# A two-block decoder kernel on one core: a regrouped recurrence solve, a padded gate, an earlier z, halved routing products and attention spread between projections

### Which function is being tuned?

```python
# first block
x = x + 0.5 * swiglu(rms_norm(x), ...)                      # ffn1
proj = rms_norm(x) @ w_in                                   # mix_in
gates = sigmoid(proj[..., aw + rs:] + gate_bias)            # gate_a, gate_r
y_attn = dilated_attention(proj[..., :aw]) @ attn_w_up
# RWKV: per head a 64x64 state, over 256 steps
state = state * w_t + (state @ a_t) b_t^T + v_t k_t^T ;  y_t = state @ r_t
y_rwkv = ((yn + bonus) * (sigmoid(zg) @ g2)) @ w_out        # z @ rwkv_out; zg has 160 columns
x = x + (gates[:D] * y_attn + gates[D:] * y_rwkv) @ w_o     # mix_out
x = x + 0.5 * swiglu(rms_norm(x), ...)                      # ffn2
# second block
x = x + retention(rms_norm(x))                              # ret
x = x + hier_moe(rms_norm(x))                               # moe 0: 4 groups of 4 experts, router first
k, v = split(rms_norm(x, kv_norm) @ w_kv) ;  k = rotary(k)
q = rotary(rms_norm(x, attn_norm) @ w_q)
x = x + softmax(mask(q k^T / sqrt(128))) v @ w_o            # moba: 8 heads of 128, 256 tokens, causal
x = x + hier_moe(rms_norm(x))                               # moe 1
out = rms_norm(x)
```

### Which lines change?

Five places change, and nothing else.

1. The solve has 18 stages. Stage 1 holds only the near products, written for two lanes at a time, 2 the wide product, 3 the scores for two lanes at a time, 4 to 7 the inverse, 8 and 9 state and values, 10 to 12 all powers, 13 to 16 all updates, 17 and 18 outputs and state. In chunk 0, stages 8 and 18 have no product. The waits are renumbered; a stage that nobody reads gives no signal.
2. The gate's second tile is used with 128 rows (the hidden columns beyond 32 are padding), and DVE splits all three hidden tiles with two operations instead of four.
3. In mix_out ACT copies the high part of z in four pieces after every second tile of gate_r, and DVE makes three of the low parts before the bias of gate_r.
4. The routing products at L1244 and L1350 are written as two halves of 64 output rows.
5. MoBA's norm uses the banks `acc`, so that k (into `wk`) may start when the first x_low are there. The attention goes by whole heads (8 instead of 16), and its steps stand between the projections of q and the tiles of moba_out.

```diff
+            return acc if name == "moba" else wk
...
-        STAGES = 14
-        BY_DVE, BY_ACT = (1, 2, 4, 5, 6, 8, 10, 12, 13), (3, 4, 5, 6, 7, 9, 11, 14)
+        STAGES = 18
+        SIGNALLED = (2, 3, 4, 5, 6, 7, 9, 10, 11, 12, 13, 14, 15, 16, 18)
+        BY_DVE, BY_ACT = (2, 3, 5, 6, 7, 13, 14, 15, 16), (4, 5, 6, 9, 10, 11, 12, 18)
...
-            everyone = range(4)
+            everyone = (0, 1, 2, 3)
             if g:
                 return [(st, everyone) for st in range(1, STAGES + 1)]
-            return [(st, lanes) for lanes in ((0, 1), (2, 3)) for st in (1, 2, 3, 4)] + \
-                [(st, everyone) for st in range(5, STAGES + 1)]
+            return [(st, lanes) for lanes in ((0, 1), (2, 3)) for st in range(1, 6)] + \
+                [(st, everyone) for st in range(6, STAGES + 1)]
...
-                        for rows, t, xt in ((slice(0, P), t_g, LORA_TILE + 1), (slice(0, 32), t_g2, LORA_TILE + 2)):
+                        for rows, t, xt in ((slice(0, P), t_g, LORA_TILE + 1), (slice(0, P), t_g2, LORA_TILE + 2)):
...
+                    dve_by, act_by = {
+                        1: (0, 0), 2: (0, 0), 3: (0, 0), 4: (2, 0), 5: (3, 4), 6: (5, 5), 7: (6, 6), 8: (3, 6), 9: (3, 6),
+                        10: (7, 9), 11: (0, 10), 12: (0, 11), 13: (7, 9), 14: (13, 10), 15: (14, 11), 16: (15, 12),
+                        17: (16, 12), 18: (16, 12)}[st]
...
+                def near_products(g, lanes):
+                    for which in range(2):
+                        for s in (0, 64):
+                            for i in lanes:
+                                p, rows, c, ts, hc = unit(g, i)
+                                keys, decayed = B8[rows, p, c * P + s:c * P + s + 64], AR[rows, 2 * p + c, 0, s:s + 64]
+                                l, r = ((keys, decayed), (decayed, keys))[which]
+                                mm(acc[i][s:s + 64, which * 64:which * 64 + 64], l, r)
+                def score_products(g, lanes):
+                    for i in lanes:
+                        p, rows, c, ts, hc = unit(g, i)
+                        mm(wk[i][:, 0:256], KD8[rows, p, ts], AR[rows, 2 * p + c].rearrange("p s t -> p (s t)"))
+                    for i in lanes:
+                        p, rows, c, ts, hc = unit(g, i)
+                        mm(wk[i][:, 256:384], B8[rows, p, ts], AR[rows, 2 * p + c, 1, :]).then_inc(lane_pe[i], 1)
...
+                    if st == 8:
+                        return halves(a[:, 256:320], decayed_a, state[rows, p, :], stop=False)
+                    if st == 9:
+                        return halves(a[:, 256:320], KA[i], Vtok[:, c, hc], start=(c == 0))
+                    if st == 10:
+                        mm(a[:, 0:P], whole, LO[i])
+                        return mm(a[:, P:2 * P], LO[i], whole)
+                    if st == 11:
+                        mm(a[:, 0:P], n_, nT)
+                        return mm(a[:, P:2 * P], nT, n_)
+                    if st == 12:
+                        return mm(a[:, 0:P], n2, n2T)
+                    if st == 13:
+                        return halves(b[:, 0:64], whole, Wl[i])
+                    if st == 14:
+                        return halves(b[:, 0:64], nT, Ul[i])
+                    if st == 15:
+                        return halves(b[:, 0:64], n2T, Ul[i])
+                    if st == 16:
+                        return halves(b[:, 0:64], N4T[i], Ul[i])
+                    if st == 17:
+                        halves(a[:, 0:64], KR[i], Vtok[:, c, hc], stop=False)
+                        last = halves(a[:, 0:64], BR[i], Ul[i], start=False, stop=(c == 0))
+                        if c == 0:
+                            mm(b[rows, 0:64], BKtok[:, 1, hc], Vtok[:, c, hc], stop=False)
+                            last = mm(b[rows, 0:64], BKtok[:, 0, hc], Ul[i], start=False)
+                        return last
+                    return halves(a[:, 0:64], decayed_r, state[rows, p, :], start=False)
...
+                        if st == 8 and g < 4 or st == 18 and g < 4:
+                            continue
+                        for together in ([lanes[n:n + 2] for n in range(0, len(lanes), 2)] if st in (1, 3)
+                                         else [(i,) for i in lanes]):
+                            for i in together:
+                                before(g, st, i)
...
-                        mm = pe.matmul(acc[tok][:, 0:ROUTE], xT[:, k, tok * P:tok * P + P],
-                                       route_w[:, k * ROUTE:k * ROUTE + ROUTE], start=(k == 0), stop=(k == KT - 1))
+                        for s in (0, 64):
+                            mm = pe.matmul(acc[tok][s:s + 64, 0:ROUTE], xT[:, k, tok * P + s:tok * P + s + 64],
+                                           route_w[:, k * ROUTE:k * ROUTE + ROUTE], start=(k == 0), stop=(k == KT - 1))
...
-                        mm = pe.matmul(acc[3][:, b * PER_GROUP:(b + 1) * PER_GROUP], slots[:, tok, b, :],
-                                       combine[:, tok, :], start=(tok == 0), stop=(tok == NT - 1))
+                        for s in (0, 64):
+                            mm = pe.matmul(acc[3][s:s + 64, b * PER_GROUP:(b + 1) * PER_GROUP], slots[:, tok, b, s:s + 64],
+                                           combine[:, tok, :], start=(tok == 0), stop=(tok == NT - 1))
...
             def s_moba():
                 norm("moba")
+                rope("moba_k", 2 * START["moba_k"], 4, 0, "moba_swap", before_x("moba"))
                 pe.wait_ge(x_low_ready, before_x("moba") + 2 * KT)
-                rope("moba_k", 2 * START["moba_k"], 4, 0, "moba_swap")
                 accumulate("moba_v", START["moba_v"], 4)
-                rope("moba_q", 2 * START["moba_q"], 4, KT, "moba_swap")
-                pe.wait_ge(rope_done, 14)
...
+                query(0)
+                query(1)
+                query(2)
+                swapped(0)
+                query(3)
                 pe.wait_ge(acc_read, 4 * (ACC["moba_v"] + 1))
-                attention(moba)
-                accumulate("moba_out", START["moba_out"], 4)
+                scores(0)
+                scores(1)
+                query(4)
+                swapped(1)
+                turn(0)
+                query(5)
+                heads(0)
+                turn(1)
+                scores(2)
+                scores(3)
+                query(6)
+                swapped(2)
+                heads(1)
+                turn(2)
+                query(7)
+                heads(2)
+                turn(3)
+                swapped(3)
+                heads(3)
+                scores(4)
+                scores(5)
...
+                accumulate("moba_out", START["moba_out"], 4,
+                           between={0: out_of(3), 1: lambda: turn(4), 2: after_one, 3: after_two, 4: after_three,
+                                    5: after_four, 6: after_five, 7: out_of(7)})
...
-                used(2 * START["attn_up"])
-                split_to(2 * START["attn_up"] + AHEAD)
                 act.wait_ge(z_done, 1)
                 for b in range(4):
+                    used(2 * START["gate_r"] + 2 * b + 2)
                     nc.scalar.activation(x_high[:, 2 * b:2 * b + 2, :], zT[:, 2 * b:2 * b + 2, :], ACT.Copy)\
                         .then_inc(z_high, 1)
+                split_to(2 * START["attn_up"] + AHEAD)
...
-                    for rows, f0, f1 in ((P, 0, 2), (32, 2, 3)):
-                        high = x_high[0:rows, LORA_TILE + f0:LORA_TILE + f1, :]
-                        op(nc.vector.tensor_copy(high, zlora[0:rows, f0:f1, :]))
-                        ins = TT(x_low[0:rows, LORA_TILE + f0:LORA_TILE + f1, :], zlora[0:rows, f0:f1, :],
-                                 high.bitcast(F32), ALU.subtract)
+                    high = x_high[:, LORA_TILE:LORA_TILE + 3, :]
+                    op(nc.vector.tensor_copy(high, zlora))
+                    ins = TT(x_low[:, LORA_TILE:LORA_TILE + 3, :], zlora, high.bitcast(F32), ALU.subtract)
...
-                biased(1, "gate_r", gate_r)
                 for b in range(4):
+                    if b == 3:
+                        biased(1, "gate_r", gate_r)
...
+                query(0)
+                masked(0)
+                masked(1)
+                normalised(0)
+                query(1)
+                normalised(1)
+                evacuate(0)
+                masked(2)
+                masked(3)
+                normalised(2)
+                query(2)
+                evacuate(1)
+                normalised(3)
+                evacuate(2)
+                query(3)
+                evacuate(3)
+                masked(4)
+                masked(5)
+                normalised(4)
+                normalised(5)
+                evacuate(4)
+                masked(6)
+                evacuate(5)
...
```

469 lines of the change are left out of this document (239 added, 230 removed).

### What did one profiled run look like?

One profiled execution on the slowest core, in us unless ns is written; L12 is line 12 of the kernel. 1 busy time (PEld: TensorE's weight loads), 2 busy tenths in 40 slices (PEclk: granted clock), 3 DMA queues, 4 the chain that ended last, 5 costly groups with the idle time before them and its releaser, 6 DMA issues.

```text
span 2057.3 us, 32977 instructions
## 1 busy us (share of the span) xinstructions
PE 1970.1 (96%) x12900; PEld 1692.0 (82%) x12900; DVE 1172.6 (57%) x1637; ACT 1138.8 (55%) x1540; POOL 774.9 (38%) x348
## 2 busy tenths in 40 slices
PE   7999989999997999999999999999989899999997
PEld 7999978888886899989787888888777688888886
DVE  2222664865454222264215888888754378888887
...
GB/s 237 184 186 184 159 113 136 118 28 3 3 103 163 175 188 183 184 144 184 144 183 242 352 348 327 353 334 332 222 123 144 87 242 353 339 333 348 337 342 117
DMA packets 59313, 425.68 MB, mean 207 GB/s; under 512 B 6576, under 2 KB 7088, under 8 KB 8112
## 3 DMA queue, kind: packets, MB, share of 16 engines
...
...
HBM read 422.79 MB, written 1.05 MB: 206 GB/s over the span
## 4 chain that ended last, share of the span: by engine, by line
PE 91%; DVE 5%; ACT 2%; issue 1%; POOL 1%; DMA 0%; SPq 0%; POOLq 0%; DVEq 0%; ACTq 0%
PE ps L716 22%; PE ps L742 18%; PE ps L1319 11%; PE ps L1041 8%; PE ps L1278 7%; PE ps L1280 7%; PE ps L1279 7%; PE ps L1266 2%; PE ps L1333 2%; PE ps L1301 1%; PE ps L762 1%; POOL w_low L673 1%; PE ps L911 1%; PE ps L816 1%; PE ps L1244 0%
## 5 line engine op out<-in xcount | busy, mean ns | idle before, releaser
L673 POOL TENSOR_TENSOR w_low<-ring,w_high 128x1024 fp32r<-128x1024 f32 x312 | 764.2, 2457 | 727.6 <-ACT w_high L1412 726.7
L1412 ACT ACTIVATE w_high<-ring 128x1024 fp32r<-128x1024 f32 x480 | 504.5, 1060 | 504.6 <-PE ps L742 226.4
L2401 DVE TENSOR_TENSOR w_low<-arena,w_high 128x1024 fp32r<-128x1024 f32 x312 | 373.6, 1223 | 49.3 <-ACT w_high L1412 46.0
L716 PE MATMUL ps<-x_high,w_high 128*128 128x256 f32 x1272 | 366.3, 288 | 11.9 <-DVE x_low L1886 11.9
L1412 ACT ACTIVATE w_high<-arena 128x1024 fp32r<-128x1024 f32 x312 | 323.7, 1060 | 67.3 <-PE ps L1280 50.5
L716 PE MATMUL ps<-x_low,w_high 128*128 128x256 f32 x1272 | 360.6, 284 | 0.0
L716 PE MATMUL ps<-x_high,w_low 128*128 128x256 f32 x1272 | 360.5, 283 | 0.0
L1278 PE MATMUL ps<-w_high,x_high 128*128 128x512 f32 x640 | 256.7, 401 | 2.8 <-DVE x_low L2483 2.8
L716 PEld LDWEIGHTS ps<-x_high,w_high 128*128 128x128 f32 x1272 | 244.6, 192 | 16.3 <-issue 8.2
L1280 PE MATMUL ps<-w_high,x_low 128*128 128x512 f32 x640 | 249.6, 390 | 0.0
L1279 PE MATMUL ps<-w_low,x_high 128*128 128x512 f32 x640 | 248.9, 389 | 0.0
...
## 6 DMA issues: line engine op xcount, KB each, us to landing
...
```

The lines of the kernel that those rows point to most:

```text
L673: nc.gpsimd.tensor_tensor(w_low[:, t % AHEAD, :], slot(SLOT[t // 2])[:, t % 2 * TW:t % 2 * TW + TW], w_high[:, t % AHEAD, :].bitcast(F32), ...
L716: mm = pe.matmul(dst, wp[rows, t % AHEAD, w], xp[rows, x0 + k, :], start=(k == 0 and n == 0), stop=(k == k_tiles - 1 and n == 2))
L1412: nc.scalar.activation(w_high[:, t % AHEAD, :], slot(SLOT[c])[:, t % 2 * TW:t % 2 * TW + TW], ACT.Copy)\
L2401: nc.vector.tensor_tensor(w_low[:, t % AHEAD, :], slot(SLOT[c])[:, t % 2 * TW:t % 2 * TW + TW], w_high[:, t % AHEAD, :].bitcast(F32), ALU. ...
```

### How long did it take before?

| | |
|---|---|
| median of 3 executions | 2059.59 us (2055.01 to 2064.23) |
| the profiled execution | 2059.2 us, its span 2057.3 us |
| busy: PE, DVE, ACT, POOL | 1970.1 (96%), 1172.6, 1138.8, 774.9 us |
| solve (L1041) | from 420.4 to 580.4 us |
| moe 0: routing at L1244 | begins at 1102.68 us |
| MoBA: first x_low of the norm, first matmul of moba_out | 1498.48 and 1623.24 us |
| moe 1: routing at L1244 | begins at 1654.38 us |

### Did it help?

Change in run time: -3.6%.

The changed kernel takes 1985.37 us (median of 4 executions, 1983.22 to 1987.99) against 2060.49 for the kernel before: a ratio of 0.9638 (95% interval 0.9611 to 0.9665), 75 us less. The forecast was 1993, 1979 to 2013, with 66 us of gain. The profiled execution took 1987.25, its span is 1985.4.

A forecast was written before the change was run, and what follows sets the result against it. The prediction took TensorE (PE), carrying 91% of the span, to bound the kernel. Solve 18, gate 7, early z 8.5, routing 6.5 and MoBA 26 sum to 66 us off 2059.2, giving 1993, range 1979 to 2013.

The forecast's parts named there:

- the rival of four quarters: Solve: four 64x64 products run at once in four quarters, 3.6 us less there, 1986 in all; chance 0.06.
- The solve: Solve: regrouping its products into stages of one shape takes 18 us off, 10 to 24, net of new waits.
- Splitting stage 6: Solve: the stage mixing two shapes, 2.05 us, becomes 1.15 as two stages, 0.9 less a group.
- the first rival: Solve: it gives its gain back to the round trips, only 6 of 18 us off, 2005; chance 0.12.
- The gate: Gate matmuls at L911: padding ends the alternation of 128-row and 32-row operands, 7 us off, 3.2 to 8.9.
- Early z: mix_out: PE's 7.21 us wait before rwkv_out mostly goes, 0.85 stays; 8.5 us off, 7 to 9.5.
- Routing: L1244 and L1350 in both expert stages: halves make records cheaper, 6.5 us off, 3 to 8.
- MoBA: From first x_low to moba_out's end: early k and attention waits filled with projections, 26 us off, 20 to 29.
- the attention's own PE work: MoBA attention: PE busy 27.6 of 41.5 us at clock 0.61, taken as 16.8 at full clock; 24.7 saved.
- The rival of half clock in the solve: Solve: small work and new waits bring clock 0.5; all of it costs 128 us, or 2120; chance 0.04.
- POOL held MoBA back: MoBA rival: SBUF-only DVE operations slowed beside POOL cost PE 3 us more each query, 2006; chance 0.12.
- SP's later fetch: MoBA's end: the next stage's weights are fetched later, costed at nothing; uncovered, it would cost 3 us.

The follow-up runs named there:

- e8: The changed kernel with powers and updates of the solve alternating in the old order; 1986.2 us, ratio 0.9646 to the kernel before.
- e2: The kernel before with the padded gate alone; ratio 0.9960 to before, 8 us off.
- e9: The changed kernel once more, unaltered; 1986.27 us, ratio 0.9635 to the kernel before.
- e6: The kernel before, gate unpadded, with all 128-row products first and the 32-row ones behind them; one execution, 2050.65 us.
- e3: The kernel before with early z alone; ratio 0.9974 to before, 5 us off.
- e4: The kernel before with the routing products in halves alone; ratio 0.9953 to before, 10 us off.
- e7: The changed kernel with the solve's near products written lane by lane; one execution, 1985.65 us.
- e10: The changed kernel with head 3's evacuation before the last rope and no wait for ACT's y copy in solve stages 1 and 2; 1978.76 us, ratio 0.9593.
- e5: The kernel before with the spread MoBA alone; ratio 0.9844 to before, 32 us off.

### Why the forecast held, and where it was off

**Chain and places: right.** All the gain lies in the five places; ffn2, ret and the expert loops did not move beyond the clock. The 1985 measured is the 1986 of the rival of four quarters, but not for its reason: the near products gave only 0.27 a group more than the forecast. MoBA and routing gave 10 more together, and 5.7 went back in two stretches that were costed at nothing.

**The solve: 18 forecast, 17.9 measured, from terms that were off both ways, and with luck.** The forecast counted neither keeping nor losing half clock; 3.1 was regained in chunk 0 and 1 and 3.4 lost in group 0, so that without either it would be about 18 too. The near products were worth 1.47 a group, not 1.2, because four quarters do run at once. The rival of four quarters was right in kind, and the 0.029 of stage 4 is a price of two quarters, not a limit of PE. That agrees with the four independent tiles of the Trainium skill (TensorEngine Tiling (Array Packing), Tiling Modes): here four records start in each 0.058. Splitting stage 6 was worth 0.02 in group 2, where 0.9 was forecast: 0.22 is the pause of issue, and stage 7 goes at the pace of the answers to stage 6. DVE (L2304) and ACT (L1729) finish one lane of it every 0.23, and PE starts the last three lanes of stage 7 0.23 apart, though the records of a lane need 0.12. These waits are too short for the profile's list of waits, and they are the round trips of the first rival, in a small way. The powers gave 0.26, and the run of four updates took most of it back (e8). In chunk 1 the groups took 20.6 to 22.2 before and take 17.2 to 18.8 now, as forecast. The waits come to the 4 of the estimate, half of them pauses of issue, which it did not have in mind.

**The gate: right, and luck on top.** e2 measured 7.31 against the forecast's 7.7; the changed kernel happened to run it at full clock (5.83). Of the seven profiles with the padded gate five show 5.83 and two, e2 and e9, 7.31; the five with the alternating gate show 13.9 to 14.7. The reason given, mixed shapes, is confirmed by e6.

**Early z: right.** 9.2 for 8.5. The step that failed is small: 0.85 of the wait was to stay, but DVE starts on the first bank before attn_up ends. In e3's profile a third of its worth went back by the clock elsewhere.

**Routing: term mis-sized, 11.3 for 6.5** (e4: 10 us). L1244 and L1350 came out as forecast (2.05, 2.05 and 1.3). What the sum left out is the work behind: with 64 short records PE keeps its clock in the matmuls up to the first expert, and the second stage went from 32.6 to 25.3 (23.8 in e4 and in e7 to e10), only 3.9 of it in L1244 itself. The forecast named half clock only inside L1244. In the first stage all seven profiles with the halves show 23.8 at full clock, and the six without them 27.8 or more at 0.94 or less.

**MoBA: mechanism right, one term mis-sized, 31.3 for 26.** The wait was put at the right place and with the right cause (head 3's evacuation behind the last rope, whose two SBUF-only operations took 2.1 each here), 2.9 for 4.7; e10 removes it. The mis-sized term is the attention's own PE work: 16.8 was taken as 27.6 busy times 0.61. PE's busy time counts the flight of each lonely matmul. By whole heads the values also need 32 records where they needed 48. From starts in the new trace a head costs about 1.5: scores 0.6 (two heads from 1524.78 to 1525.97), a turn 0.25 (1529.89 to 1530.14), values 0.66 (1533.09 to the next turn at 1533.75). That is 12 for eight heads, or 4 to 5 less than 16.8; how much of it is the flight and how much the fewer records is not shown. Waits and half clock came to 1.8 less than forecast (2.9, 1.3 and 1.7 for 4.7, 1.0 and 2). Against that, q cut into pieces takes 24.7 from start to start, where 192 matmuls of 0.12 are 23.0. PE's timeline of these (start, duration):

```profile
1524.78 0.46 PE L1395 MATMUL ps<-arena 128*128 128x128 f32 x2 [0.61 <-DVE arena L2070]
...
1525.97 0.47 PE L735 MATMUL ps<-x_high,w_high 128*128 128x256 f32 x1
...
1529.89 0.49 PE L1407 MATMUL ps<-con,arena 128*128 128x128 f32 x3
1530.14 0.36 PE L735 MATMUL ps<-x_high,w_high 128*128 128x256 f32 x1
```

k kept its full clock in this profile, the better of the two cases left open; in e9 it did not.

**The rival of half clock in the solve** did not happen, beyond the 10 us in group 0 of the first profile. POOL held MoBA back only in the one wait: the SBUF-only operations take 2.0 to 2.5 beside POOL, but most stand where PE has projections to do. The two in front of head 3's evacuation take 2.06 and 2.05 where 0.69 is their time without POOL; the 2.7 between are near the 2.9 of the wait.

**The last expert stage** lost 3.2 in the first profile and 2.1 in e9 against before. No DMA wait shows; in a window of 23 us at the end PE's clock is 0.77 after the same waits as before, where it was 0.95 (first row):

```profile
2034.30:2057.30 23.00, 11.82 (x44) 7.40 (x42) 10.58 (x14) 8.23 (x13) 0.00 (x0) 0.95 0.19 68
```

```profile
1962.00:1985.00 23.00, 12.73 (x36) 8.21 (x36) 8.65 (x12) 6.63 (x11) 0.00 (x0) 0.77 0.19 68
```

So SP's later fetch cost nothing, as forecast: e5, which has it, takes 370.3 for this stage as before. The loss goes with the halves of the routing: e4, with the old fetch, takes 372.1, and every other profile with the halves 372.1 to 373.4. In each of them PE falls to half clock some 20 us before the end, once more than before; why it does so there is not shown. The halves thus cost about 2 us of what they give, a term that the forecast did not have.
